# Eight edits around a router's norm, an expert gather, two mixers and a last layer norm in an fp32 kernel on one core

## The chip, the cores and the metric

One core of a Trainium2 chip. The metric is the device time of one execution in microseconds (us), lower is better. Each engine (TensorE or PE, VectorE or DVE, ScalarE or ACT, GpSimd or POOL, SyncE or SP) runs its own list of instructions, and they wait for each other on semaphores.

## The reference, cut to what matters

One vision block with a mixture of experts, then two layers of FFN, mixer, FFN, each with a layer norm behind it, for 512 tokens of 1024 columns. What is computed where the edits are:

```
hf = _modulate(x, sh_f, sc_f)              # rms norm, scale row, shift row
p_g = softmax(t @ rg_w + rg_b)             # 4 groups
e_all = einsum('nd,gde->nge', t, re_w) + re_b   # 4 groups x 4 experts: 20 logits per token in all
...                                        # top group, top 2 experts in it, gates
x = x + g_f * sum over the two experts     # 16 experts, D_EXPERT = 512
for l in range(2):
    x = layernorm(ALPHA * x + 0.5 * swiglu(x))      # D_FF = 2816
    x = layernorm(ALPHA * x + mixer(x))             # conv, recurrence, windowed attention of 8 heads
    x = layernorm(ALPHA * x + 0.5 * swiglu(x))
```

## The kernel before, in words

Tokens are in 4 blocks of 128 rows (`xtok[:, b, :]`). Every large product is done in three fp32r passes: a weight tile of 128x1024 is loaded by SP into a ring of `raw` tiles (`load_tile`, L1646), ScalarE rounds it to a high part (`split_hi`, L1652), VectorE subtracts that for the low part (`split_lo`, L1656), and TensorE multiplies (L1660 to L1662). The order on each engine is written out by hand; nothing plans it.

**Router (block at L1139).** VectorE scales token block b by its root and by the scale row (`scaled`, L1230) and adds the shift row (`shifted`, L1233), one block behind the other. TensorE turns each block into 8 chunks (L1196) when it is ready; the chunks of the last block let ScalarE and VectorE copy `hfT` out of PSUM (L1174, L1242). The 20 logits come out as `[20, 512]`: 8 products with `router_w` stationary and 512 columns moving (L1202; each fp32 product is two passes, so 16 instructions), then ScalarE adds the bias (L1179), four small transposes turn it back (L1206), and VectorE copies the logits (L1269). A long chain of small VectorE operations follows; it gives each token its two expert slots, and the block goes on to the expert products.

**Experts (block at L1367) and gather.** The last rows go out to `expert_rows` in DRAM; ScalarE waits for the store and raises `e_all`, GpSimd waits for it, and the block ends. In the next block (L1840) SP loads the first four weight tiles of the FFN, GpSimd issues 8 indirect gathers of 128 rows (L1850), VectorE splits two weight tiles, then adds the gathered rows to blocks 0 and 1 (`added`, L1864), and TensorE turns these (L1815) and starts the FFN's first products.

**FFN (block at L1928, stages 0, 2, 3, 5).** At its end the first two tiles of the next stage are split ahead (`ahead.tiles`). The second one goes into a ring slot that is free only when the last product of the stage is done. The last two token blocks have their layer norm at the start of the next stage: `ln_sums_dve` (L1768 to L1781), a root on ScalarE (L1786), `ln_finish_dve` (L1791 to L1797), then the transposes of L1815. In the last stage both norms run in the stage, and SP stores the rows.

**Mixer (stages 1 and 4), three blocks.** L2189: input products, 28 of the convolution's taps on VectorE (L2369: two SBUF inputs each), gates. L2446: attention, head by head (scores, maxima, exponentials, transposes, outputs, and `normalised`, L2573), and GpSimd's one product of 128x1024 (L2454), which is the block's first instruction there. L2617: transposes of the attention output (L2685), copies into high and low part (L2628, L2648), the convolution's norm (L2650 to L2657), and the output products.

Of the kernel before, what the change touches and what calls it, by code (L numbers as in the profile page):

```python
# [13 lines left out]
P = 128  # L14
SEQ = 512
# [105 lines left out]
def shared(nc, ctx):  # L121
# [13 lines left out]
    S.w_hi, S.w_lo, S.w_used = sem("w_hi_ready"), sem("w_lo_ready"), sem("w_used")  # L135
    return S

def first_block(nc, ctx0, S, A, stop=None):
# [968 lines left out]
    def scatter(i):  # L1108
# [10 lines left out]
    rbT = sb(rt, "router_b", [20, 1])  # L1119
# [4 lines left out]
    lgT = sb(rt, "logitsT", [20, SEQ])  # L1124
# [12 lines left out]
    q_ld, q_n, q_tr, q_ev, q_ev_v, q_lgT, q_lgT_out, q_lg, q_e1, q_e2, q_m, q_rk, q_x, q_hh, q_slots, q_in, q_xs = [sem("rt_" + n) for n in (  # L1137
        "loaded", "norm", "tr", "evac", "evac_v", "logitsT", "logitsT_out", "logits", "exp_in", "exp_out", "mask", "rank", "ones_set", "rows_hi", "slots", "first_hot", "first_rows")]
    with nc.Block() as block:  # L1139
        @block.sync  # L1140
        def _(sp):
            for d, n in ((rw[:, :, :], "router_w"), (lower[:, :], "before"), (first4[:, :], "first4"), (jrow[:, :], "jrow")):
                sp.dma_start(d, A[n]).then_inc(q_ld, 16)
            sp.dma_start(rbT[0:4, :], A["rg_b"][0].unsqueeze(1)).then_inc(q_ld, 16)
            sp.dma_start(rbT[4:20, :], A["re_b"][0].rearrange("g e -> (g e)").unsqueeze(1)).then_inc(q_ld, 16)
# [4 lines left out]
            sp.wait_ge(q_n, TB)  # L1150
# [4 lines left out]
        @block.gpsimd  # L1155
        def _(pool):
            nc.gpsimd.memset(ones[:, :], 1.0)
            nc.gpsimd.memset(unit16[:, :], 1.0)
            nc.gpsimd.memset(r16[:, 4, 0, :], 0.0)
            pool.drain().then_inc(q_x, 1)  # L1160
            pool.wait_ge(q_slots, 1)
            for i in range(5):
                scatter(i)

        @block.scalar
        def _(act):
# [8 lines left out]
            for b in range(TB):  # L1175
                act.wait_ge(q_n, b + 1)
                nc.scalar.activation(hf_hi[:, b, :], hf[:, b, :], ACT.Copy).then_inc(q_hh, 1)
            act.wait_ge(q_lgT, 1)
            nc.scalar.activation(lgT[:, :], PS[0:20, 0, :], ACT.Identity, bias=rbT[:, 0:1]).then_inc(q_lgT_out, 1)  # L1179
# [12 lines left out]
        def _(pe):  # L1192
            for b in range(TB):
                pe.wait_ge(q_n, b + 1)
# [5 lines left out]
            for kc in range(KC):  # L1200
                pe.wait_ge(q_ev_v if kc % 2 else q_ev, kc // 2 + 1)
                last = nc.tensor.matmul(PS[0:20, 0, :], rw[:, kc, :], hfT[:, kc, :], start=kc == 0, stop=kc == KC - 1)  # L1202
            last.then_inc(q_lgT, 1)
            pe.wait_ge(q_lgT_out, 1)
            for b in range(TB):
                last = nc.tensor.transpose(PS[:, 1, b * 20:(b + 1) * 20], lgT[:, b * P:(b + 1) * P], ident[0:20, 0:20])  # L1206
# [15 lines left out]
        def _(dve):  # L1222
# [12 lines left out]
            for b in range(TB):  # L1235
                dr()
                if b + 1 < TB:
                    scaled(b + 1)
                shifted(b)
# [8 lines left out]
            for b in range(TB):  # L1248
                dve.wait_ge(q_hh, b + 1)
# [19 lines left out]
            V.tensor_copy(lg.rearrange("p s e -> p (s e)"), PS[:, 1, 0:SETS * 4])  # L1269
# [97 lines left out]
    with nc.Block() as block:  # L1367
# [228 lines left out]
    S.ys, S.slot_i, S.gates, S.y_rows = ys, slot_i, gates, raw_more  # L1596
# [30 lines left out]
def second_block(nc, ctx, S, A, out):  # L1627
# [145 lines left out]
    def ln_sums_dve(dve, half):  # L1773
        for b in (2 * half, 2 * half + 1):
            sums(b, 1)
        dve.drain()  # L1776
        for b in (2 * half, 2 * half + 1):
            half_stats(b, 1)
        dve.drain()  # L1779
        for b in (2 * half, 2 * half + 1):  # L1780
# [3 lines left out]
    def ln_root_act(act, s, half):  # L1784
        act.wait_ge(ln_var, 2 * s + half + 1)
        nc.scalar.activation(rstd[:, 2 * half:2 * half + 2], meanvar[:, 2 * half:2 * half + 2, 1], ACT.Sqrt, bias=eps[:, 0:1]).then_inc(ln_rstd, 1)  # L1786

    def ln_finish_dve(dve, s, half, rows_done=None):
        at = slice(2 * half, 2 * half + 2)
# [1013 lines left out]
```

## Time and profile before

| | |
|---|---|
| median of 3 runs | 2616.94 us (2616.81 to 2618.58) |
| the profiled execution's own time | 2617.32 us |
| its span in the profile | 2615.5 us |
| PE busy (matmul) | 2465.8 us, 94% |
| DVE busy | 1412.0 us, 54% |
| ACT busy | 1013.5 us, 39% |
| POOL busy | 54.3 us, 2% |
| instructions | 33377 |

The span runs from the first instruction to the last of one profiled execution; 1.8 us of its own time lie around it. Busy PE counts overlapping matmuls by their modelled ends, so it is not PE at its peak.

### The profile page before, as it was taken

To read this page: it belongs to the slowest core of one execution; us is meant where nothing else is said; L and a number is where in the kernel's file an instruction comes from. 1 tells how busy PE (TensorE), PEld (TensorE's weight loads), DVE (VectorE), ACT (ScalarE), POOL (GpSimd) and SP (SyncE) were. 2 spreads that over 40 slices of the span, in tenths; PEclk is the share of its full clock that TensorE was granted. 3 is DMA by queue.
4 is the path that set the end of the run, shared out by engine and by line. 5 is a ranking of instruction groups with operands and counts; after the bars stand their busy time and mean duration, and the time that the engine had idled before them with its cause. 6 is when DMAs were issued, how large, how long until landed. Compare 5 with 4: busy or idle time off the path is not lost. (4 is left out here: it accounts for less than half of the span.)

```text
span 2615.5 us, 33377 instructions
## 1 busy us (share of the span) xinstructions
PE 2465.8 (94%) x12238; PEld 2051.4 (78%) x12238; DVE 1412.0 (54%) x2055; ACT 1013.5 (39%) x1448; POOL 54.3 (2%) x84
## 2 busy tenths in 40 slices
PE   7998959999699999998999999999999988999998
PEld 4877837888588888786798888888888867988886
DVE  5887578999643332588733323533323786533324
ACT  6345347777422221246332222222222454322211
POOL 0011010000100000000000000000000000000000
PEclk9999979999899999999999999999999999999999
DMA  6764659999643332330333334323323312333332
GB/s 241 284 214 141 258 222 370 402 407 403 255 120 96 96 96 91 99 88 33 97 97 96 96 97 119 91 78 97 97 90 105 92 57 65 97 90 96 97 95 73
DMA packets 310486, 381.62 MB, mean 146 GB/s; under 512 B 14540, under 2 KB 227180, under 8 KB 310262
## 3 DMA queue, kind: packets, MB, share of 16 engines
q1 hardware_dynamic: 300744, 345.10, 39.7%
q0 software_dynamic: 6896, 26.22, 2.6%
q10 hardware_dynamic: 2750, 8.99, 0.8%
q8 instruction: 63, 1.03, 0.2%
q14 instruction: 33, 0.27, 0.0%
HBM read 346.17 MB, written 34.10 MB: 145 GB/s over the span
## 5 line engine op out<-in xcount | busy, mean ns | idle before, releaser
L1656 DVE TENSOR_TENSOR w_part_lo<-w_raw,w_part_hi 128x1024 fp32r<-128x1024 f32 x252 | 308.3, 1225 | 734.3 <-ACT w_part_hi L1652 733.5
L1652 ACT ACTIVATE w_part_hi<-w_raw 128x1024 fp32r<-128x1024 f32 x252 | 266.9, 1062 | 794.5 <-PE PS L1662 760.2
L1660 PE MATMUL PS<-xT_hi,w_part_hi 128*128 128x512 f32 (+1 forms) x1472 | 556.7, 378 | 14.2 <-PEq L1928 8.3
L1661 PE MATMUL PS<-xT_lo,w_part_hi 128*128 128x512 f32 (+1 forms) x1472 | 555.0, 377 | 0.0
L1662 PE MATMUL PS<-xT_hi,w_part_lo 128*128 128x512 f32 (+1 forms) x1472 | 555.0, 377 | 0.0
L1660 PEld LDWEIGHTS PS<-xT_hi,w_part_hi 128*128 128x128 f32 x1472 | 279.8, 190 | 67.8 <-DVE w_part_lo L1656 15.7
L1661 PEld LDWEIGHTS PS<-xT_lo,w_part_hi 128*128 128x128 f32 x1472 | 279.5, 190 | 50.1 <-issue 0.2
L1662 PEld LDWEIGHTS PS<-xT_hi,w_part_lo 128*128 128x128 f32 x1472 | 279.6, 190 | 49.9
L1660 PE MATMUL PS<-w_part_hi,h_hi 128*128 128x512 f32 x576 | 228.1, 396 | 0.0
L1661 PE MATMUL PS<-w_part_lo,h_hi 128*128 128x512 f32 x576 | 227.8, 395 | 0.0
L1662 PE MATMUL PS<-w_part_hi,h_lo 128*128 128x512 f32 x576 | 227.8, 395 | 0.0
L1660 PE MATMUL PS<-xT_hi,h_hi 128*128 128x256 f32 (+1 forms) x512 | 160.0, 312 | 5.8 <-DVE h_lo L1656 5.8
L1661 PE MATMUL PS<-xT_lo,h_hi 128*128 128x256 f32 (+1 forms) x512 | 159.4, 311 | 0.0
L1662 PE MATMUL PS<-xT_hi,h_lo 128*128 128x256 f32 (+1 forms) x512 | 159.3, 311 | 0.0
L1962 ACT ACTIVATE h_hi<-hsum 128x512 f32 (+1 forms) x104 | 59.0, 568 | 200.6 <-DVE hsum L2011 200.6
L1662 PEld LDWEIGHTS PS<-w_part_hi,h_lo 128*128 128x128 f32 x576 | 108.3, 188 | 26.1
L1661 PEld LDWEIGHTS PS<-w_part_lo,h_hi 128*128 128x128 f32 x576 | 108.3, 188 | 26.0
L1660 PEld LDWEIGHTS PS<-w_part_hi,h_hi 128*128 128x128 f32 x576 | 108.3, 188 | 25.9
L1105 DVE TENSOR_TENSOR xT_lo<-expert_w_raw,xT_hi 128x1024 fp32r<-128x1024 f32 x102 | 120.4, 1219 | 9.3 <-ACT xT_hi L1484 9.2
L1484 ACT ACTIVATE xT_hi<-expert_w_raw 128x1024 fp32r<-128x1024 f32 x98 | 103.9, 1060 | 36.8 <-PE PS L171 36.8
L2013 DVE TENSOR_TENSOR h_lo<-hsum,h_hi 128x512 f32 (+1 forms) x104 | 63.5, 611 | 83.0 <-ACT h_hi L1962 83.0
L1660 PEld LDWEIGHTS PS<-xT_hi,h_hi 128*128 128x128 f32 x512 | 98.6, 193 | 12.3 <-DVE h_lo L1656 6.5
(470 smaller groups left out, 4052.4 us busy)
## 6 DMA issues: line engine op xcount, KB each, us to landing
expert_w_raw<-in_w SPq DMA_DIRECT2D x136, 512.0 KB, 7.3
w_raw<-in_ffn_w_gate SPq DMA_DIRECT2D x88, 512.0 KB, 3.8
w_raw<-in_ffn_w_up SPq DMA_DIRECT2D x88, 512.0 KB, 3.8
w_raw<-in_ffn_w_down SPq DMA_DIRECT2D x88, 512.0 KB, 3.8
w_raw<-in_w SPq DMA_DIRECT2D x68, 512.0 KB, 6.3
w_raw<-in_w_in SPq DMA_DIRECT2D x56, 512.0 KB, 4.8
late_raw<-in_w_ada SPq DMA_DIRECT2D x32, 512.0 KB, 5.7
w_raw<-in_w_out SPq DMA_DIRECT2D x24, 512.0 KB, 4.8
```

The lines of the kernel that those rows point to most:

```text
L1105: nc.vector.tensor_tensor(e_wlo(t.slot), e_raw(t.slot), e_whi(t.slot).bitcast(f32), ALU.subtract).then_inc(e_lo, 1)
L1484: nc.scalar.activation(e_whi(t.slot), e_raw(t.slot), ACT.Copy).then_inc(e_hi, 1)
L1652: nc.scalar.activation(t.hi, raw[t.n % 4], ACT.Copy).then_inc(w_hi, 1)
L1656: nc.vector.tensor_tensor(t.lo, raw[t.n % 4], t.hi.bitcast(f32), ALU.subtract).then_inc(w_lo, 1)
L1660: nc.tensor.matmul(out, a[0][a_at], b[0][b_at], start=first, stop=False, skip_group_check=True)
L1661: nc.tensor.matmul(out, a[0][a_at], b[1][b_at], start=False, stop=False, skip_group_check=True)
L1662: return nc.tensor.matmul(out, a[1][a_at], b[0][b_at], start=False, stop=last, skip_group_check=True)
L1962: nc.scalar.activation(h_hi[:, ds(w.i, 1), w.cols], hsum[:, w.two:w.two + 1, 0:w.width], ACT.Copy).then_inc(f["h_hi_ready"], 1)
L2013: V.tensor_tensor(h_lo[:, ds(w.i, 1), w.cols], hsum[:, w.two:w.two + 1, 0:w.width], h_hi[:, ds(w.i, 1), w.cols].bitcast(f32), ALU.subtract ...
```

## The change

Eight edits go together:

1. Router's norm: VectorE scales all four token blocks but adds the shift row to blocks 0 and 2 only; GpSimd adds it to blocks 1 and 3. TensorE, ScalarE and VectorE then take the blocks in the order 0, 2, 1, 3.
2. Router's logits: `hfT` is stationary (128x128), `router_w` moves (20 columns): 32 products, 64 instructions, that give token rows at once. The bias is a row on all partitions, added by VectorE in what was a copy. ScalarE's bias step and four transposes are gone.
3. The 8 gathers move from the block at L1840 to the end of the experts' block, behind `e_all`.
4. The first of block 2's two expert rows is added before the FFN's first chunks are turned, not behind them.
5. From an FFN to the stage behind it (three places), the second tile is split at the start of the next stage, first thing on ScalarE and VectorE, not at the end of this one.
6. The last norm is done for token block 2 and block 3 apart: TensorE does the last six down tiles for block 2, then for block 3.
7. The three blocks of a mixer are one. What was released by the barriers now waits on semaphores: GpSimd's product waits for `gates_out`, the first scores for the last low part.
8. In it the heads run in the order 0, 2, 1, 3, 4, 6, 5, 7; the transposes of the attention output are taken between the last heads, and so are their copies and the splits of the first output tiles. The first output product waits for three low parts, the second for four.

```diff
+    q_sc, q_p = sem("rt_scaled"), sem("rt_norm_odd")
+    EVEN_FIRST = [0, 2, 1, 3]
+
+    def normed(b):
+        return (q_p, q_n)[b % 2 == 0], b // 2 + 1
...
+            for b in (1, 3):
+                pool.wait_ge(q_sc, b // 2 + 1)
+                nc.gpsimd.tensor_tensor(hf[:, b, :], hf[:, b, :], shf_row, ALU.add).then_inc(q_p, 1)
...
             for b in range(TB):
-                last = nc.tensor.transpose(PS[:, 1, b * 20:(b + 1) * 20], lgT[:, b * P:(b + 1) * P], ident[0:20, 0:20])
+                for kc in range(KC):
+                    if b == 0:
+                        pe.wait_ge(q_ev_v if kc % 2 else q_ev, kc // 2 + 1)
+                    last = nc.tensor.matmul(PS[:, 0, b * 20:(b + 1) * 20], hfT[:, kc, b * P:(b + 1) * P], rw[:, kc, :], start=kc == 0, stop=kc == KC - 1)
             last.then_inc(q_lg, 1)
...
+            scaled(1)
+            dr().then_inc(q_sc, 1)
             scaled(0)
-            for b in range(TB):
-                dr()
-                if b + 1 < TB:
-                    scaled(b + 1)
-                shifted(b)
+            dr()
+            scaled(3)
+            shifted(0)
+            dr().then_inc(q_sc, 1)
+            scaled(2)
+            dr()
+            shifted(2)
...
             pool.wait_ge(e_all, 1)
+            for b in range(TB):
+                for k in range(2):
+                    nc.gpsimd.indirect_dma_start(out=raw_more[:, 2 * b + k, :], out_offset=None, in_=ys[:, :], in_offset=bass.IndirectOffsetOnAxis(ap=slot_i[:, k, b:b + 1], axis=0)).then_inc(S.y_in[b], 16)
...
             added(0)
             added(1)
+            added(2, (0,))
             for kc in range(KC):
                 turn_dve(dve, 0, 0, kc)
-            added(2)
+            added(2, (1,))
             added(3)
...
+                        if s - 1 not in MIXERS:
+                            split_lo(T(1))
                         ln_sums_dve(dve, 1)
...
-                        split_lo(ahead.tiles[1])
...
-                        ln_sums_dve(dve, 1)
-                        ln_finish_dve(dve, s, 1, rows_final)
+                        for i in range(2):
+                            dve.wait_ge(*((w_used, T(N_FFN - 1).used) if i else (third_done, 1)))
+                            ln_sums_dve(dve, 1, (2 + i,))
+                            ln_finish_dve(dve, s, 1, rows_final, (2 + i,), i)
...
+                    if final:
+                        for n in range(N_DOWN - 6, N_DOWN):
+                            last = down(n, (2,))
+                        last.then_inc(third_done, 1)
...
+                        down(n, (3,) if final else (2, 3)).then_inc(w_used, 1)
...
+                    pool.wait_ge(m["gates_out"], 2 * l + 2)
+                    nc.gpsimd.tensor_tensor(xc[:, :, :], xc[:, :, :], i_g[:, :, :], ALU.mult).then_inc(m["gated_in"], 1)
...
+                        if u == QH - 1:
+                            pe.wait_ge(m["scores_read"], U + QH - 1)
+                            pe.wait_ge(m["o_out"], U + 4)
+                            o_turn(0)
+                            o_turn(1)
+                        if u == QH:
+                            pe.wait_ge(m["scores_read"], U + QH)
+                            pe.wait_ge(m["o_out"], U + 6)
+                            o_turn(2)
...
+                    pe.wait_ge(m["o_out"], U + QH)
+                    o_turn(3)
...
+                        if u == 6:
+                            split_hi(TO(0))
+                        if u == 7:
+                            y_hi(0)
+                            y_hi(1)
+                    y_hi(2)
+                    y_hi(3)
+                    split_hi(TO(1))
```

## Rows read from the trace of the kernel before

**Rows 1.** what TensorE waited for, whole span (us in all, times, longest us)

```profile
PE PS L1815 <- DVE xtok L1864: 20.3, 1, 20.3
...
PE PS L1660 <- PEq L1928: 8.3, 3, 2.9
PE PS L2685 <- PEq L2446: 6.1, 2, 3.1
```

**Rows 2.** timeline of the router (start us, us, engine, line, operation, xcount, [idle before])

```profile
334.35 2.64 DVE L1230 SCALAR_TENSOR_TENSOR h_ffn<-xtok,sum_of_squares,w_raw 128x1024 f32<-128x1024 f32 x2
...
338.19 1.97 PE L1196 MATMUL PS<-identity,h_ffn 128*128 128x128 f32 x8 [8.00 <-DVE h_ffn L1233]
...
341.94 2.53 DVE L1233 TENSOR_TENSOR h_ffn<-h_ffn,w_raw 128x1024 f32<-128x1024 f32 x2
...
345.15 2.48 DVE L1242 COPY hfT<-PS 128x512 f32<-128x512 f32 x4 [0.67 <-PE PS L1196]
...
354.04 0.24 DVE L1269 COPY r<-PS 128x80 f32<-128x80 f32 x1 [1.32 <-PE PS L1206]
```

**Rows 3.** stretches: busy of PE, PEld, DVE, ACT, POOL, then granted clock, DMA

```profile
334.00:346.00 12.00, 6.70 (x33) 5.58 (x34) 10.80 (x11) 0.96 (x2) 0.29 (x3) 0.57 0.75 275
346.00:354.00 8.00, 7.23 (x20) 1.72 (x18) 6.59 (x11) 6.04 (x9) 0.00 (x0) 1.00 1.03 415
354.00:360.00 6.00, 1.08 (x4) 0.93 (x4) 4.14 (x21) 4.32 (x7) 0.00 (x0) 0.84 0.17 70
```

**Rows 4.** GpSimd beside VectorE: timeline, L458 (ns min/median/max), timeline

```profile
1199.42 2.37 POOL L2454 TENSOR_TENSOR lru_conv_l<-lru_conv_l,gate_i_l 128x1024 f32<-128x1024 f32 x1 [95.08 <-POOLq L2189]
...
L458 POOL CAST xT_lo<-xT_hi x8: 601/612/1664, 179.9 to 185.5; 64x512 fp32r<-64x512 f32 x8
...
186.51 1.64 DVE L571 TENSOR_TENSOR w_raw<-k_tok 128x1024 f32<-128x1024 f32 x1
```

**Rows 5.** timeline, TensorE: fp32 passes, 128 weight columns, two moving

```profile
34.52 1.94 PE L310 MATMUL PS<-cond_sum,five_rows 5*128 5x2 f32 x16
```

**Rows 6.** gather: drain of the block at L1840 (ns), then timeline

```profile
L1840 POOLq DRAIN  x1: 15217/15217/15217, 708.4 to 708.4; - x1
...
704.50 0.40 SPq L1646 DMA_DIRECT2D w_raw<-in_ffn_w_gate  x1
...
705.24 1.00 POOL L1850 DMA_INDIRECT expert_w_raw<-expert_rows,slot_index  x1 [325.90 <-POOLq L1367]
...
708.62 1.06 ACT L1652 ACTIVATE w_part_hi<-w_raw 128x1024 fp32r<-128x1024 f32 x1 [15.94 <-DMA w_raw<-in_ffn_w_gate]
...
719.82 3.67 PE L1815 MATMUL PS<-identity,xtok 128*128 128x128 f32 x16 [20.25 <-DVE xtok L1864]
```

**Rows 7.** timeline behind an FFN: mixer of stage 1, FFN of stage 3

```profile
1113.29 1.97 PE L1815 MATMUL PS<-identity,xtok 128*128 128x128 f32 x16 [0.59 <-DVE xtok L1797]
...
1677.42 1.28 DVE L1797 SCALAR_TENSOR_TENSOR xtok<-xtok,ln_rstd,ln_b_row 128x1024 f32<-128x1024 f32 x1
...
1681.09 1.91 PE L1815 MATMUL PS<-identity,xtok 128*128 128x128 f32 x16
```

**Rows 8.** timeline, VectorE, behind the last product

```profile
2603.85 1.29 DVE L1768 SCALAR_TENSOR_TENSOR xtok<-xtok,PS 128x512 f32<-128x512 f32 x2 [8.16 <-PE PS L1662]
```

**Rows 9.** timeline of the first mixer

```profile
1192.83 2.90 DVE L2369 SCALAR_TENSOR_TENSOR conv_sum_l<-glu_padded_l,mix_small_l,conv_sum_l 128x512 f32<-128x512 f32 x4
...
1193.15 0.68 ACT L2325 ACTIVATE gate_i_l<-PS,mix_small_l 128x512 f32<-128x512 f32 x1
...
1199.34 1.29 DVE L2577 TENSOR_TENSOR conv_sum_l<-conv_sum_l,PS 128x512 f32<-128x512 f32 x2 [0.71 <-PEq L2189]
...
1242.94 0.42 DVE L2573 TENSOR_TENSOR attn_out_l<-PS,row_sum_l 128x256 f32<-128x256 f32 x1 [1.14 <-PE PS L2489]
...
1245.95 3.42 PE L2685 MATMUL PS<-identity,attn_out_l 128*128 128x128 f32 x16 [3.05 <-PEq L2446]
...
1258.09 1.23 DVE L2657 TENSOR_TENSOR xT_lo<-conv_square_l,xT_hi 128x1024 fp32r<-128x1024 f32 x1 [1.60 <-ACT xT_hi L2634]
```

More of the change, by code:

```diff
@@ L135, in shared @@
     S.w_hi, S.w_lo, S.w_used = sem("w_hi_ready"), sem("w_lo_ready"), sem("w_used")
+    S.y_in = [sem(f"y_rows{b}") for b in range(TB)]
     return S
@@ L1866, in added @@
                         dve.drain()
-                last.then_inc(rows_in, 1)
+                if 1 in which:
+                    last.then_inc(rows_in, 1)
             for k in range(2):
@@ L2001, in _ @@
                                 split_hi(ahead.tiles[0])
-                        split_hi(ahead.tiles[1])
                 @block.vector
@@ L2204, in _ @@
                     norm_rows(sp, s)
+                    for n in range(4):
+                        load_tile(sp, Unplaced(TO(0).n + n), mout_src(l, n))
+                    for n in range(4, N_MOUT):
+                        load_tile(sp, TO(n), mout_src(l, n))
+                    ahead.load(sp)
                 @block.gpsimd
@@ L2260, in _, with scores @@
                     last.then_inc(m["taps_done"], 1)
+                    def scores(u):
+                        p, at = OF[u] % 2, 2 * (u % 2)
+                        if u >= 2:
+                            pe.wait_ge(m["scores_read"], U + u - 1)
+                        for b in range(TB):
+                            k0 = P if b == 0 else 0
+                            out, rows, keys = PS[:, at + b // 2, b % 2 * BAND + k0:(b % 2 + 1) * BAND], slice(b * P, (b + 1) * P), slice(b * P - P + k0, (b + 1) * P)
+                            nc.tensor.matmul(out, q_parts[:, OF[u], rows], k_hi[:, p, keys], start=b % 2 == 0, stop=False, skip_group_check=True)
+                            last = nc.tensor.matmul(out, q_parts[:, OF[u], rows], k_lo[:, p, keys], start=False, stop=b % 2 == 1, skip_group_check=True)
+                            if b % 2 == 1:
+                                last.then_inc(m["scores_done"], 1)
@@ new lines, in o_turn @@
+                    def o_turn(k):
+                        kc = O_ORDER[k]
+                        for b in range(TB):
+                            last = nc.tensor.transpose(PS[:, k, b * P:(b + 1) * P], o_tok[:, b, kc * P:(kc + 1) * P], ident[:, :])
+                        last.then_inc(m["otr_done"], 1)
+                    pe.wait_ge(m["evac"], E + N_MIN + 6)
+                    pe.wait_ge(m["q_lo"], 5 * l + 5)
+                    scores(0)
+                    pe.wait_ge(m["gates_out"], 2 * l + 2)
@@ new lines, in _, with out_rows @@
+                    pe.wait_ge(m["o_out"], U + QH)
+                    o_turn(3)
+                    def out_rows(n, blocks, start, stop):
+                        half, kp = n // 4, MOUT_ORDER[n % 4]
+                        t = TO(n)
+                        pe.wait_ge(w_lo, t.made)
+                        if n < 2:
+                            pe.wait_ge(m["y_ready"], l * 4 + n + 3)
+                        if n == 2:
+                            pe.wait_ge(m["conv_ready"], l + 1)
+                        if n == 4:
+                            pe.wait_ge(m["y_ready"], l * 4 + 4)
+                        for b in blocks:
+                            for kk in range(2):
+                                last = product(PS[:, (0 if half else 4) + b, :], XT, (slice(None), 2 * kp + kk, slice(b * P, (b + 1) * P)), (t.hi, t.lo), (slice(None), slice(kk * HALF, (kk + 1) * HALF)),
+                                               n == start and kk == 0, n == stop and kk == 1)
+                        last.then_inc(w_used, 1)
@@ L2338, in _ @@
+                    act.wait_ge(m["o_done"], U + QH)
+                    for n in range(3, N_MOUT):
+                        split_hi(TO(n))
+                    ln_root_act(act, s, 0)
+                    split_hi(ahead.tiles[0])
+                    for kc in range(KC):
+                        turn_act(act, s + 1, 0, kc)
+                        if kc == 3:
+                            split_hi(ahead.tiles[1])
                 @block.vector
```

367 lines of the change are left out of this document (150 added, 217 removed).

## The prediction, made before the changed kernel was run

> **What bounds the kernel now.** I read first what TensorE waited for over the span [rows 1]: it is busy nearly all the time, so an edit is worth what it takes from or adds to the few places where it stands still. The reader is to see three of them: 20.3 us for the gathered expert rows, 8.3 us in three waits at the barrier behind an FFN, 6.1 us in two waits at the barrier before a mixer's output products. Then I read the timelines of those places, of the router and of the end of the program.
>
> In the router a chain over all engines sets the end. VectorE scales and shifts block after block, the last shift is done at 344.47, the copies of the last chunks start at 345.15, and the logits are copied at 354.04 [rows 2]. TensorE had a granted clock of 0.57 of 2.4 GHz on average up to 346, 1.00 up to 354, and 0.84 in the stretch behind it, where it did little [rows 3]: it falls to 1.2 GHz in an idle stretch and rises when work has gone on for a while.
>
> **Router, norm (edit 1).** Removed from VectorE: two shifts of 1.27 (2.53 for two). Left: four scalings of 1.32 and two shifts, 7.8 us with the waits between. Added on GpSimd: two additions of 128x1024 with two SBUF inputs, 2.37 each as its product in the mixer shows [rows 4]. If both engines could read at the same time, the last shift of VectorE would be done near 342.1 and GpSimd's too. But the trace shows that they take turns: the same cast of L458 took 0.61 and, beside a VectorE subtraction with two SBUF inputs, 1.66; and L571, two SBUF inputs behind such a cast, took 1.64 [rows 4], where a VectorE operation of that size takes 1.27 [rows 2]. Every scaling and shift here has two SBUF inputs, and so have both additions of GpSimd. So I add them up: 334.35 + 7.6 + 2 x 2.37 = 346.7 for the last shift, of block 2, which is second in TensorE's order. The Trainium skill has this as a rule that speaks against the edit (SBUF — State Buffer, "SBUF: two separate sides"): a VectorE operation with two SBUF inputs and a GpSimd operation that reads SBUF share a port pair as an exclusive lock; whoever starts first has it for its whole length. The trace agrees.
>
> **Router, order and logits (edits 1, 2).** Block 0 is turned at once; blocks 2, 1 and 3 then stand behind 346.7, 24 transposes in a row. At the low clock eight take 1.97 [rows 2], 0.22 apiece with the length of the last one off. 16 of them go ahead of the last block's: 350.2, and the first copy at 350.7, where before it was 345.15. The four copies of VectorE take 2.48 [rows 2]: 353.3. The products of block 0 keep up with the copies; the 48 passes of the three other blocks come behind. No row has this shape; the nearest has 128 weight columns and two moving, 16 passes in 1.94 [rows 5], 0.115 each. 48 x 0.115 = 5.5. With 0.5 for the last pass, its drain and the hand-over the logits are read at 359.3, against 354.04: **+5.3**. Bounds: with no taking of turns the same sum starts at 342.1, the copies near 345.4, the logits near 354.2, +0.2; at the low clock a pass takes as long as a transpose, 0.22, and adds 48 x 0.105 = 5.0 on top, +10.3. The wider bias row (two loads on SP's queue) and ScalarE's lost bias step cost nothing: TensorE waits for `hfT` later than for any load, and ScalarE is not the last.
>
> **Gather (edits 3, 4).** Before, SP loads from 704.50, the first gather is at 705.24, ScalarE has its first tile at 708.62, and the turning starts at 719.82 [rows 6]. GpSimd's drain in that block lasted from 708.4 to 723.6 [rows 6], which nobody noticed, since VectorE was busy longer. After the edit that drain is in front of a barrier that everybody needs. The gathers start about 1.3 us earlier, at 703.9; eight of them at 1.27 (1.0 busy and 0.3 between) are issued by 714. They move 8 x 512 KB, which alone takes some 11 us, and the drain waits for the landing: the barrier opens near 717.3, 12.9 later than the 704.4 of before. Then SP loads, ScalarE has a tile 4 us later (721.3), the high and low parts of two tiles are ready at 724.8, and only then VectorE adds four rows (5.3, at 1.3 each [rows 2]), since the splits stand before them in its list: the turning starts at 730.2, +10.4. Half of block 2's addition (1.3) is now taken before the chunks, where VectorE would wait for ScalarE anyway; it is gone behind them, where VectorE sets the end of the block: -1.3. Sum **+9.1**. Bounds: if the drain waits only until the last gather is issued, the barrier opens at 714.5, +6.3; if the gathers land as slowly as before, +11.
>
> **Behind the FFNs (edit 5).** TensorE no longer waits for its last tile's split: it goes on 2.4 us earlier at each of three places. But behind it VectorE has the same list as before: it starts the sums of the norm at the same time as now, since the split that stood before the barrier now stands behind it. In the mixers TensorE waited 0.59 for the normalised rows before it turned them [rows 7], so nothing is gained; instead it stands still for 4.7 us there, falls to the low clock and pays 1.5 when it resumes, +1.5 twice (bounds 0 and 3.4 for the pair). In stage 3 VectorE has the rows at 1678.70 and TensorE turned them at 1681.09 [rows 7]: -2.3. Sum **+0.7**.
>
> **Last norm (edit 6).** Behind the last product VectorE had sums of 1.29, statistics as long, and four operations of 1.28. Block 2's share is now done beside the products of block 3: half of the sums and of the statistics (1.3) [rows 8] and two operations of the four (2.6): **-3.9**. The products are as many as before.
>
> **Mixers (edits 7, 8).** The barrier at L2189 cost VectorE 0.71 [rows 9]; that goes. But GpSimd's product, held back by that barrier, now starts when the gates are out, at 1193.9, between taps of the convolution on VectorE with two SBUF inputs [rows 9]. It takes its turn of 2.37 [rows 4] from the chain that the first scores wait for: +2.37 - 0.65 = +1.7. At the end, outputs are read by 1243.36; then came two splits, the barrier, and 16 transposes from 1245.95 that took 3.42 [rows 9]: the products started near 1249.1. Now only the last four transposes and one low part come behind: 1244.6, -4.5. The convolution's norm, done at 1259.3 [rows 9], comes only 3.1 earlier, and the third product needs it: back 0.8. Sum per mixer -2.0, **-4.0** for two. Bounds: -8.7 without turns, -2 if the new transposes delay the last heads.
>
> **Sum.** 5.3 + 9.1 + 0.7 - 3.9 - 4.0 = **+7.2** on the profiled execution's own 2617.3: 2624.5; the median lies 0.4 below that execution, so I predict **2624.1**. About 0.2%, some 5.2 us, is what a measurement of this kernel can tell from no change.
>
> **Rivals.** (a) *No taking of turns between GpSimd's additions and VectorE* (not slower): 0.2 + 9.1 + 0.7 - 3.9 - 8.7 = -2.6, 2614.3. For it: both cases in the trace are of casts, and the mixer's product ran beside VectorE unharmed, though that read PSUM. It decides if the norm's last shift comes before 344.5. (b) *The gathers don't hold the block*: they go out early and VectorE finds the rows waiting, -1.4 - 1.3 in place of +9.1, in all -4.6, 2612.3. 
> **How the numbers follow.** Forecast 0.62, (a) 0.14, (b) 0.07, (c) 0.12, other 0.05. The range goes from (a) to a little above (c): 2614 to 2631. The forecast's own range is 2620 to 2629. Slower by over 0.2%: four fifths of the forecast and (c), 0.63; within: the rest, (a), half of (b), 0.28; faster 0.09.
>
> **What would show it.** GpSimd's first addition from about 335.8 taking 3.5 us or more, a scaling of VectorE over 2 us, logits near 359; SP's first FFN load near 717 and the turning near 730; TensorE waiting more than 4 us before the turning in the mixers; the last VectorE operation 8.6 behind the last product's start of sums falling to 4.7; a tap of 3 us near 1196. A first FFN load before 710 or equal-length additions of 2.4 would prove the sum wrong.

## The result, and the profile after

The changed kernel took **2631.50 us** (median of five runs, 2631.28 to 2632.48) against 2618.20 for the kernel before in the same comparison (2616.81 to 2620.28): ratio 1.0051, interval 1.0039 to 1.0064. It is 13.3 us slower. The forecast was 2624.1, with 2614 to 2631: the sign was right, the forecast change of +7.2 is little more than half of the measured one, and the range missed the time by 0.5 us. Of the 7.4 us between forecast and measurement 1.3 are not the change's: the kernel before took 2618.20 here, and the forecast started from its 2616.94. The profiled executions stand 14.8 us apart in their spans (2615.5 and 2630.3).

The instrument for finding where time went is a table of landmarks that both kernels have: the start of one operation at the edge of each stage, from the timelines. Each difference belongs to one stretch, and beside it stands what the prediction's terms gave for it.

| stretch, ended by the start of | before | after | longer by | predicted |
|---|---|---|---|---|
| router's reciprocal (VectorE) | 334.10 | 335.59 | +1.5 | 0 |
| logits read (VectorE) | 354.04 | 361.89 | +6.4 | +5.3 |
| last expert rows taken from PSUM (VectorE) | 699.69 | 706.05 | -1.5 | 0 |
| turning of the gathered rows (TensorE) | 719.82 | 740.74 | +14.6 | +10.4 |
| turning of the second half, stage 0 | 743.02 | 763.28 | -0.7 | -1.3 |
| turning in the first mixer | 1113.29 | 1133.94 | +0.4 | 0 |
| its first scores | 1199.34 | 1224.34 | +4.4 | +3.2 |
| turning behind that mixer | 1288.98 | 1310.18 | -3.8 | -3.7 |
| turning at the end of stage 3 | 2030.33 | 2051.34 | -0.2 | -2.3 |
| turning in the second mixer | 2051.38 | 2073.17 | +0.8 | 0 |
| its first scores | 2138.14 | 2162.34 | +2.4 | +3.2 |
| turning behind that mixer | 2229.32 | 2247.53 | -6.0 | -3.7 |
| end of VectorE's last operation | 2612.49 | 2627.28 | -3.4 | -3.9 |
| sum | | | +14.8 | +7.2 |

TensorE's waits, summed over the program (us in all, times, longest), against [rows 1]:

```profile
PE PS L1835 <- DVE xtok L1878: 34.8, 1, 34.8
PE PS L1205 <- DVE h_ffn L1240: 14.4, 2, 11.5
...
PE PS L1835 <- DVE xtok L1817: 8.0, 3, 3.6
PE PS L2306 <- DVE k_lo_l L2577: 7.3, 2, 3.8
...
PE PS L1674 <- PEq L1944: 3.9, 3, 1.4
```

The reader sees most of the change here. The wait for the gathered rows grew by 14.5. The waits at the barriers behind the FFNs shrank from 8.3 to 3.9, as edit 5 wanted. In their place three waits, 8.0 us in all, stand in front of the turning in the stage behind, where TensorE had waited 0.59 us in the first mixer [rows 7]. What the list can't show is work that runs longer at a lower clock.

**The router**, against [rows 2] (start, duration, engine, line, operation):

```profile
335.84 6.18 DVE L1237 SCALAR_TENSOR_TENSOR h_ffn<-xtok,sum_of_squares,w_raw 128x1024 f32<-128x1024 f32 x3
...
337.24 2.34 POOL L1171 TENSOR_TENSOR h_ffn<-h_ffn,w_raw 128x1024 f32<-128x1024 f32 x1 [1.39 <-DVEq L1242]
...
343.28 2.35 POOL L1171 TENSOR_TENSOR h_ffn<-h_ffn,w_raw 128x1024 f32<-128x1024 f32 x1 [3.70 <-DVEq L1247]
...
343.29 3.42 DVE L1237 SCALAR_TENSOR_TENSOR h_ffn<-xtok,sum_of_squares,w_raw 128x1024 f32<-128x1024 f32 x1
346.79 1.23 DVE L1240 TENSOR_TENSOR h_ffn<-h_ffn,w_raw 128x1024 f32<-128x1024 f32 x1
...
352.26 9.60 PE L1213 MATMUL PS<-router_w,hfT 128*128 128x20 f32 x64
...
361.89 0.24 DVE L1280 TENSOR_TENSOR r<-PS,router_b 128x80 f32<-128x80 f32 x1 [2.71 <-PE PS L1213]
```

The scaling at 343.29 started 0.01 behind GpSimd's addition and took 3.42 in place of 1.28: it lay still for 2.1 us. The second of the three scalings from 335.84 on started with GpSimd's first addition at 337.24 and took 3.42 as well. GpSimd's additions took 2.34 and 2.35, as alone [rows 4]. The Trainium skill says the same (SBUF — State Buffer, "Who interferes with whom"): issue order decides who blocks, and the second one blocks wholly. The trace agrees but for 0.2 us: a wait for the whole addition and then 1.28 would be 3.6. The prediction expected it to be GpSimd that is held at first (an addition of 3.5 us); VectorE was, both times, and the sum is the same: the last shift came 12.4 behind the reciprocal where the sum had 12.6.

TensorE's clock in the logits (busy time of PE, PEld, DVE, ACT, POOL, then granted clock, DMA), against [rows 3]:

```profile
346.00:350.00 4.00, 1.93 (x9) 1.93 (x10) 1.94 (x2) 0.00 (x0) 0.00 (x0) 0.50 1.03 415
350.00:354.00 4.00, 3.99 (x31) 3.70 (x29) 2.38 (x4) 2.48 (x5) 0.00 (x0) 0.89 1.03 410
354.00:358.00 4.00, 4.00 (x35) 3.92 (x35) 3.89 (x9) 4.00 (x5) 0.00 (x0) 0.96 0.74 294
358.00:362.00 4.00, 3.85 (x19) 3.74 (x18) 1.29 (x3) 3.47 (x4) 0.00 (x0) 0.50 0.00 0
```

It rose to 2.4 GHz during the transposes and fell back to 1.2 GHz near 358 while the passes of 20 columns ran without a gap, 3.85 us busy in 4. From 354 to 358 a pass took 0.114 us (35 in 4.00), from 358 on 0.20 (19 in 3.85). That is rival (c) in part, in the last of the passes.

**The gather**, against [rows 6] (GpSimd's drain in ns, then the timeline):

```profile
L1378 POOLq DRAIN  x1: 15671/15671/15671, 710.2 to 710.2; - x1
...
710.39 0.99 POOL L1422 DMA_INDIRECT expert_w_raw<-expert_rows,slot_index  x1 [323.05 <-ACTq L1549]
...
719.20 0.94 POOL L1422 DMA_INDIRECT expert_w_raw<-expert_rows,slot_index  x1 [0.30 <-issue]
...
726.07 0.40 SPq L1660 DMA_DIRECT2D w_raw<-in_ffn_w_gate  x1
...
731.45 1.06 ACT L1666 ACTIVATE w_part_hi<-w_raw 128x1024 fp32r<-128x1024 f32 x1 [32.41 <-DMA w_raw<-in_ffn_w_gate]
...
740.74 3.68 PE L1835 MATMUL PS<-identity,xtok 128*128 128x128 f32 x16 [34.81 <-DVE xtok L1878]
```

The barrier that closes the experts' block opened 5.8 us behind the last issue. The four other engines stood until 726. The trace also has the landing of each gather, and it is the landing that the drain follows: the last gather landed at 725.35 and the drain ended at 725.84. In the kernel before these were 723.22 and 723.59, and in runs 1, 2 and 8 below the drain ended 0.3 to 0.5 us behind the last landing too. SyncE's drain doesn't wait like this. In the kernel before it lasted 0.12 us, while the four FFN loads that SyncE had issued landed between 708.60 and 724.40:

```profile
L1840 SPq DRAIN  x1: 124/124/124, 708.5 to 708.5; - x1
```

**The mixer**, against [rows 9]:

```profile
1216.46 4.84 DVE L2564 SCALAR_TENSOR_TENSOR conv_sum_l<-glu_padded_l,mix_small_l,conv_sum_l 128x512 f32<-128x512 f32 x4
...
1217.55 2.54 POOL L2252 TENSOR_TENSOR lru_conv_l<-lru_conv_l,gate_i_l 128x1024 f32<-128x1024 f32 x1 [94.81 <-ACTq L2466]
```

The taps took 4.84 in place of 2.90, since GpSimd's product had moved in among them.

At the mixer's end, the last read of the outputs and the first output product (kernel before, then changed kernel):

```profile
1249.40 0.47 PE L1660 MATMUL PS<-w_part_hi,xT_hi 128*128 128x512 f32 x1
```

```profile
1268.82 0.42 DVE L2665 TENSOR_TENSOR attn_out_l<-PS,row_sum_l 128x256 f32<-128x256 f32 x1 [0.38 <-PE PS L2330]
...
1269.99 0.47 PE L1674 MATMUL PS<-w_part_hi,xT_hi 128*128 128x512 f32 x1
```

The product starts 0.75 us behind the last read in both mixers, where it had started 6.04 behind it (1243.36 to 1249.40 in the first).

### The profile page after: what moved, and what is told of

The parts are those of the page before. It is cut to its first block and busy times, and to the rows that moved or that the text cites. A ratio compares the mean times of both kernels' runs of the same rounds, so it can differ in the third digit from the quotient of the medians.

```text
span 2630.3 us, 33436 instructions
## 1 busy us (share of the span) xinstructions
PE 2465.8 (94%) x12282; PEld 2054.4 (78%) x12282; DVE 1417.1 (54%) x2054; ACT 1011.0 (38%) x1448; POOL 57.9 (2%) x86
## 5 line engine op out<-in xcount | busy, mean ns | idle before, releaser
L1674 PEld LDWEIGHTS PS<-xT_hi,h_hi 128*128 128x128 f32 x512 | 98.5, 192 | 12.6 <-DVE h_lo L1670 6.8
```

What stands on the lines that cost most here:

```text
L1674: nc.tensor.matmul(out, a[0][a_at], b[0][b_at], start=first, stop=False, skip_group_check=True)
```

## The experiments

Eleven kernels, each timed in 5 to 12 executions beside 15 to 23 of the kernel before. The changed kernel is in none of these comparisons: "nearer to the kernel before" sets a run's distance against the changed kernel's 13.3. Each interval is 4 to 7 us wide, so the medians alone can't settle an effect of 1 to 3 us.

Three things vary between the traces, whatever the edit. With both router edits the logits are read 26.3 us behind the reciprocal (changed kernel, and the first run below) or 28.8 to 29.0 (five of the runs below): in the latter the clock rises later in the transposes (the first copy comes after 16.4, not 15.9) and falls earlier in the passes. With neither edit they are read after 19.8 to 21.3. The first expert rows come 67.3 to 71.7 behind the logits, in the kernel before 69.4. And in the mixers the same wait of TensorE lowers its clock in some executions and not in others (run 6). So a verdict is read from the stretch where the edit acts, and the median has to agree.

| run | median | before beside it | ratio, interval |
|---|---|---|---|
| gathers back in the next block | 2615.8 | 2619.1 | 0.9990, 0.9981 to 0.9999 |
| four gathers early, four late | 2627.0 | 2619.1 | 1.0028, 1.0017 to 1.0040 |
| norm on VectorE alone | 2625.0 | 2619.1 | 1.0022, 1.0013 to 1.0032 |
| old form of the logits | 2631.2 | 2619.1 | 1.0045, 1.0031 to 1.0059 |
| second tile split ahead (mixers) | 2628.9 | 2618.1 | 1.0036, 1.0023 to 1.0049 |
| gap filled with idle transposes | 2629.8 | 2618.1 | 1.0043, 1.0030 to 1.0056 |
| GpSimd's product late | 2625.4 | 2618.1 | 1.0027, 1.0017 to 1.0037 |
| additions ahead of the splits | 2624.8 | 2618.1 | 1.0027, 1.0019 to 1.0036 |
| every costly part taken back | 2598.0 | 2618.2 | 0.9922, 0.9908 to 0.9935 |
| last norm alone, on the kernel before | 2613.2 | 2618.2 | 0.9981, 0.9972 to 0.9991 |
| as the ninth, product at the gates | 2607.2 | 2618.2 | 0.9956, 0.9942 to 0.9969 |

**1. Gathers back in the next block.**

```diff
@@ experts' block, gpsimd
             pool.wait_ge(e_all, 1)
-            for b in range(TB):
-                for k in range(2):
-                    nc.gpsimd.indirect_dma_start(...)
@@ next block
+        @block.gpsimd
+        def _(pool):
+            for b in range(TB):
+                for k in range(2):
+                    nc.gpsimd.indirect_dma_start(...)
```

> The changed kernel with the eight gathers back in the first block of the second half, all else as changed. Theory A (the experts' block cannot close before GpSimd's gathers have landed): the first load of an FFN tile comes again within 1 us of the last experts' work, about 20 us earlier than in the changed kernel less the 6 us that the router still costs, the turning of the rows 14.5 us earlier; 2617.5 us in all, equal to the kernel before within 2 us. Rival B (the gathers go out while the expert rows are still being written and are slowed by those writes, wherever they stand): half or less comes back, 2624 us or more, with gathers that still take over 12 us from first issue to last landing.

The same drain, and SP's first load:

```profile
L1378 POOLq DRAIN  x1: 303/303/303, 710.7 to 710.7; - x1
...
711.24 0.40 SPq L1657 DMA_DIRECT2D w_raw<-in_ffn_w_gate  x1
```

From the last expert rows to the turning it took 20.13 us, as before the change (20.13); the changed kernel took 34.69. Theory A holds, and rival B is out: all of the 14.6 us came back. The router's loss is still in this kernel, yet it is 3.3 us faster than the kernel before: edit 6 and the mixers' gain, with 2.7 us less from the turning to the second half's turning (edit 4 and the clock, 0.84 in this stretch against 0.78).

**2. Half of the gathers.** As run 1, with blocks 0 and 1 left early and blocks 2 and 3 moved.

> The changed kernel with four gathers (token blocks 0 and 1) at the end of the experts' block and four in the next. Theory A, with a price per gather: four fewer issues of 1.25 us each before the barrier, and 2 MB less to land; the first FFN tile is loaded 5 to 7 us earlier than in the changed kernel, 9 to 11 us after the first gather instead of 15.7, and the turning is as much earlier; 2625.5 us. Rival C (a fixed price of the wait on GpSimd, however many gathers there are): the first load comes as late as now within 1.5 us, 2630 us or more. Rival B: about 2629 us.

```profile
L1378 POOLq DRAIN  x1: 10318/10318/10318, 712.7 to 712.7; - x1
...
723.29 0.40 SPq L1660 DMA_DIRECT2D w_raw<-in_ffn_w_gate  x1
```

10.3 us for four, 15.7 for eight: 5.0 us plus 1.34 per gather. That is an issue of 1.25 each and a tail behind the last, 5.3 us with four and 5.8 with eight. Rival C (a fixed price) is out; a fixed part exists. The median is 5.4 nearer to the kernel before than the changed kernel's.

**3. Norm on VectorE alone, new logits.** VectorE's list of the kernel before, no addition on GpSimd, `EVEN_FIRST = [0, 1, 2, 3]`.

> The changed kernel with the router's four shifts back on VectorE, in the old order of blocks, and the new form of the logits kept. Theory A (turns at the SBUF port cost 2.1 us, and two blocks of transposes more stand behind the last shift): the last shift is done 10.4 us after the router's block starts, not 12.5, the first copy 11.1 after it, not 16.0; 4.9 us less, 2626.6 us. Rival D (the new form of the logits is the costly part, the norm next to nothing): under 2 us less, 2630 us.

```profile
342.21 2.54 DVE L1235 TENSOR_TENSOR h_ffn<-h_ffn,w_raw 128x1024 f32<-128x1024 f32 x2
...
346.95 10.57 PE L1208 MATMUL PS<-router_w,hfT 128*128 128x20 f32 x64
```

From the reciprocal (334.37) the last shift was done after 10.4, the first copy came after 11.3 (changed kernel 15.9), the logits after 23.2 (26.3; before 19.9). So the norm costs 4.6 up to the copies; the new logits cost 2.9 from there (11.9 against 9.0), and more alone than with the new norm, since the clock fell earlier: 64 passes in 10.57. The total came down by more (from 13.3 over the kernel before to 5.9); 3.0 us of that lie in the first mixer, which the edit doesn't touch: TensorE's clock stayed up there behind the same wait (run 6).

**4. Old form of the logits, new norm.** The 16 passes of 512 columns, ScalarE's bias and the four transposes are back.

> The changed kernel with the old form of the logits (20 weight columns, 512 moving, bias on ScalarE, four transposes back) and the new norm kept. Theory A: the copies start as late as in the changed kernel, and from there the old form takes 8.9 us to the logits as before, the new one took 10.4; 1.5 us less, 2630 us. Rival D: the old form brings 5 us back, 2626.5 us.

The logits came 25.6 behind the reciprocal, 9.2 behind the first copy; 0.7 less than in the changed kernel, 3.3 less than in the executions where the clock fell early. The median is 1.2 nearer to the kernel before, which by itself tells nothing. The passes of 512 columns kept it, in the stretch where those of 20 lost it:

```profile
358.00:362.00 4.00, 3.09 (x11) 0.76 (x9) 2.51 (x4) 1.87 (x3) 0.00 (x0) 1.00 0.00 1
```

Runs 3 and 4 together: edit 1 alone costs 5.6 us to the logits, edit 2 alone 3.3, both 6.4 to 9.0. Neither part of the router's change pays, and rival D is wrong: the norm is the larger part.

**5. Second tile split ahead of the barrier, mixers only.**

```diff
@@ ffn, end of scalar and of vector
+                        if s + 1 in MIXERS:
+                            split_hi(ahead.tiles[1])
@@ mixer, start
-                    split_hi(T(1))
```

> The changed kernel with the second tile of a mixer split ahead of the barrier again, as before the change (between two FFN stages it stays behind it). Theory G (TensorE starts early, then stands 3.6 us before the turning, and pays for it at the low clock): the wait before the turning falls below 1 us in both mixers, from the turning to the first scores 2.0 us less in the first mixer and 1.2 less in the second, and the turning itself 0.5 earlier; 3.5 to 4.5 us less in all, 2628 us where the changed kernel has 2632 beside the kernel before at 2619. Rival H (VectorE's list sets the mixer's first half, wherever the split stands): less than 1 us, 2631.5 us.

The turning came 0.8 us earlier in both mixers, and from it to the first scores 2.6 and 1.7 less than in the changed kernel: 5.9 us in the trace. The median shows 2.5, for this execution reached the last expert rows 5.2 later, before the edit acts. The wait before the turning fell to 0.48 and 0.47. Theory G holds; it had put the earlier turning at 0.5. The 0.8 show what the changed kernel does: the split lies behind the barrier, in front of VectorE's sums.

**6. The gap filled.** To tell the clock from the order of the work, TensorE does idle work where it stood.

```diff
                     for u in range(3):
                         unit(u)
+                    for _ in range(28):
+                        nc.tensor.transpose(PS[:, 4, 0:P], ident[:, :], ident[:, :])
                     transposes(pe, s, 1)
```

> The changed kernel with 28 idle transposes of the identity on TensorE ahead of the mixers' turning (3.1 us of work at the full clock, into a bank that is written over), so that it doesn't stand still there; nothing else is moved. Theory G: the 16 transposes take 2.0 us in place of 3.7, and the products behind them run at 0.12 from the start; 2.0 to 2.5 us less to the first scores in the first mixer, over 1 us in the second, 2628.5 us in all. Rival H: the same time as the changed kernel within 1 us, 2632 us, the transposes being quicker and the wait behind them longer.

The turning of the first mixer, in the changed kernel and then with the gap filled:

```profile
1133.94 3.67 PE L1835 MATMUL PS<-identity,xtok 128*128 128x128 f32 x16 [3.62 <-DVE xtok L1817]
```

```profile
1134.86 3.22 PE L2273 MATMUL PS<-identity 128*128 128x128 f32 x28
1138.64 1.97 PE L1835 MATMUL PS<-identity,xtok 128*128 128x128 f32 x16 [0.56 <-DVE xtok L1817]
```

The granted clock there, in the same kernel (last column but two):

```profile
1134.86:1138.10 3.24, 3.22 (x30) 2.98 (x28) 3.17 (x3) 1.53 (x2) 0.00 (x0) 1.00 0.38 90
1138.60:1142.60 4.00, 3.96 (x35) 3.97 (x36) 3.58 (x6) 1.54 (x4) 0.00 (x0) 1.00 1.14 310
```

Nothing but idle work was added, and from the turning to the first scores it took 2.5 and 1.6 us less (87.9 and 87.6 in place of 90.4 and 89.2). The median is 11.7 over the kernel before, 1.6 nearer than the changed kernel's, and doesn't decide between the two theories; the traces do, for chance made the same test. Seven kernels (changed kernel, runs 1 to 4, 7 and 8) have this wait, of 3.5 to 3.6 us, in both mixers. In eleven of the fourteen cases the clock fell and the 16 transposes took 2.4 to 3.7 us. In three it stayed up, as here in run 3:

```profile
1130.68 1.97 PE L1826 MATMUL PS<-identity,xtok 128*128 128x128 f32 x16 [3.54 <-DVE xtok L1808]
```

Leaving out run 7, whose edit acts before the scores, the first scores came 87.3 and 87.4 us behind the turning where the clock stayed, and 89.0 to 90.4 where it fell. So the wait itself costs nothing, and the cause is the clock behind it, shown.

These rows also bear on a rule: the Trainium skill (TensorE: Matmul & The Clock Gate, "Part 4: PE-mode transpose") says that the full clock doesn't engage for transposes. Here TensorE did 44 transposes and nothing else from 1134.9 to 1140.6 at a granted clock of 1.00. In the router of the changed kernel the clock even rose while only transposes ran: it was 0.50 from 346 to 350 and 0.89 from 350 to 354, and the first pass came at 352.26. The measurement decides.

**7. GpSimd's product held back.**

```diff
                     pool.wait_ge(m["gates_out"], 2 * l + 2)
+                    pool.wait_ge(m["q_lo"], 5 * l + 5)
```

> The changed kernel with GpSimd's product of the mixer started only when the low parts of the keys are done, so that it no longer lies beside the last convolution taps. Theory I (the port is taken from the taps): the four operations of the last two taps take 2.9 us in place of 4.8, the first scores are 1.9 us earlier in both mixers, and nothing is lost behind them; 3.8 us less, 2628 us. Rival J (VectorE isn't what the first scores wait for, or the product is then missed by the scan): the taps are quicker, but the scores come at the same time, or the end of the heads is later by as much; 2632 us.

```profile
1221.40 2.90 DVE L2565 SCALAR_TENSOR_TENSOR conv_sum_l<-glu_padded_l,mix_small_l,conv_sum_l 128x512 f32<-128x512 f32 x4
```

The taps are back at 2.90, TensorE's wait for the keys' low part fell from 3.75 to 1.82 in the first mixer. To the first scores it took 2.0 and 3.7 less, from there to the next turning 1.2 less and 0.3 more; the median is 6.0 nearer to the kernel before. Rival J is out. But it is more than the 3.8 of theory I, and 1.5 of the 3.7 are not the edit's: in the second mixer the clock stayed up at the turning, ahead of the product. The 1.2 less behind the first scores are the clock too, as runs 9 and 11 show.

**8. Additions ahead of the splits** in VectorE's list of the next block.

> The changed kernel with VectorE adding the gathered rows before it makes the low parts of the first two FFN tiles. Theory A: the rows have all landed when the barrier opens, so the four additions fill the wait for the tiles; the turning comes 0.3 us before the first high part of a tile, 9 us earlier than in the changed kernel, and the first products 6 to 7 us earlier, 2625.5 us. Rival K (the rows haven't landed when the barrier opens; it waits for the issues only, and VectorE would now wait for the gathers): the first addition starts over 2 us after the first load of an FFN tile, and less than 3 us are gained, 2630 us.

```profile
726.46 6.41 DVE L1878 SCALAR_TENSOR_TENSOR xtok<-expert_w_raw,gates,xtok 128x1024 f32<-128x1024 f32 x5 [18.84 <-PEq L1378]
```

Five additions without a wait between them, the first 0.06 behind SP's first load: all rows had landed when the barrier opened (the last at 725.68, the drain ended at 726.17). Rival K is out. The turning came 9.4 us earlier, the one of the second half 7.2, the median 6.6. Part of edit 3's loss lay in VectorE's list: with the rows already there, the additions should not stand behind splits that wait for a load.

**9. Every costly part taken back.** Runs 1, 3, 4, 5 and 7 in one kernel.

> The changed kernel with every part taken back that the runs so far showed to cost: the norm's shifts on VectorE and the old form of the logits, the gathers in the next block, the mixers' second tile split ahead of the barrier, GpSimd's product held until the keys' low parts are done. Kept: half of block 2's addition ahead of the turning, the split behind the barrier between two FFN stages, the last norm by single blocks, one block for each mixer with the new order of heads. If the parts add up: last norm -3.6, from the first scores to the turning behind each mixer -3.8 and -5, the barrier inside the mixers -0.7 twice, the rest -1 to -2; about 15 us less than the kernel before, 2603 us beside 2618.5. If the parts only worked together with what was taken back (the taps and the clock make up for each other), 2610 us or more.

20.1 us faster than the kernel before, where the parts were to give 15. The traces stand 18.1 apart: 13.2 of it lie between the first scores and the turning behind the two mixers, where 8.8 were expected, 3.8 in the last norm, 2.1 behind the turning of the gathered rows. Of the 13.2, 5.3 per mixer are the earlier output product; the heads are 1.3 and 1.4 shorter than in the kernel before.

**11.** The same, with GpSimd's product at the gates.

> The same as the kernel with every costly part taken back, but GpSimd's product starts at the gates as in the changed kernel. The port's turn alone, twice, away from the low clock: the first scores 1.9 us later in each mixer than in its sister run, 2607 us if that has 2603. If the gain in the run with the late product came from the clock of TensorE, the two differ by less than 1 us.

The stretch behind the first scores, run 9 (two mixers), then run 11:

```profile
1200.00:1208.00 8.00, 7.07 (x34) 4.54 (x34) 7.53 (x26) 3.67 (x15) 2.37 (x1) 1.00 0.00 0
...
2131.00:2139.00 8.00, 6.87 (x32) 4.37 (x33) 7.50 (x27) 4.12 (x14) 2.38 (x1) 1.00 0.00 0
```

```profile
1202.70:1210.70 8.00, 7.57 (x27) 5.26 (x27) 5.38 (x16) 2.27 (x9) 0.00 (x0) 0.61 0.00 0
...
2140.00:2148.00 8.00, 6.87 (x29) 4.55 (x30) 6.04 (x20) 2.27 (x9) 0.00 (x0) 0.79 0.00 0
```

With the product among the taps TensorE stood 3.8 and 3.6 us before the first scores and began the heads at 1.2 GHz; with the product late it stood 1.8 and 1.4 and kept 2.4. From the turning in the mixer to the one behind it, run 11 took 4.4 us more in the first mixer and 5.0 in the second, 9.3 in all, and the medians differ by 9.1. The expectation had 3.8 if the port alone counts and under 1 if the clock alone does; it is neither, both count. In the first mixer 1.9 lie ahead of the first scores, as the port's turn, and 2.5 behind them. There run 11 has nothing of GpSimd's beside the heads, and run 9 has the whole product (2.37), so the port can't be the cause; the clock is: behind the longer wait the heads begin at 1.2 GHz. In the second mixer 3.8 lie ahead of the first scores and 1.1 behind. Of the 3.8, 1.7 stand at the turning already, where run 11's clock fell behind a wait of 1.98 (0.49 in run 9), 2.1 about the taps. The edit isn't the reason for that wait: in the 21 us ahead of the turning run 11 had a granted clock of 1.00 and run 9 of 0.92, so TensorE was done earlier in run 11 and stood longer. The kernel before, too, fell to 1.2 GHz at its first scores, behind a wait of 2.38 at its barrier (0.79 in the 8 us from there, in both mixers).

**10. Last norm alone**, edit 6 on the kernel before.

> The kernel before with the last norm by single blocks and nothing else. The step as predicted, with what the changed kernel's trace showed: from the turning ahead of the last FFN to the end 3.4 to 3.9 us less, 2614.8 us beside 2618.5. Rival: the six products of block 2 taken out of their pairs cost TensorE as much (24 products behind shorter loads of weights), under 1 us less.

3.8 us less from the last FFN's second turning to the end, 5.0 in the median, whose interval (2.4 to 7.3 us) holds both. The rival is out.

## Why the prediction was right or wrong

**What it got right.** That TensorE's few waits price every edit, that the change as a whole loses, and by which parts: gather first, router second. Rival (a), no taking of turns, is refuted by the 3.42 us scaling; rival (b), gathers that don't hold the block, by the drain of 15.7 us. Their own deciding points said so: the last shift was done at 348.02, not before 344.5, and the first FFN load came at 726.07, not before 706. The figure of rival (a) has a slip: the same sum from 342.1 gives 354.7 and +0.7, not +0.2.

**Router, +5.3 predicted, +6.4 measured.** The norm was sized within 0.2 us. The term that was too small is the 48 passes at 0.115 [rows 5]. The row was a good one: at the high clock a pass took 0.114. But the clock fell behind 358, a pass then took 0.20, and the 64 passes took 9.60, 0.150 each. Rival (c) named this and had a chance of 0.12; in five of the seven profiled executions with both edits the clock fell earlier and the logits came some 2.6 us later still. The wrong step is "the mean up to 346 is 0.57" as evidence against (c): that the clock rises in the transposes is no evidence that it stays in the passes behind them.

**Gather, +9.1 predicted, +13.9 measured: the largest miss.** The mechanism was right, two sizes were off. The barrier was put 12.9 us later and came 15.2 later. The step that failed is "the barrier opens near 717.3": it took eight gathers as limited by their bytes, 13.4 us from the first issue, which leaves 3.3 from the last issue to the barrier, where 5.8 passed. The first gather landed 4.2 us behind its issue, the last landed 10.8 behind the first, and with 0.7 more to the first load that makes 15.7. From the first load to the turning the sum had 12.9 and it took 14.7: the tile reached ScalarE 5.4 behind its load, not 4, and the two splits took 4.1, not 3.5.

**Behind the FFNs, +0.7 predicted, about +4 measured.** The step that failed is "it starts the sums of the norm at the same time as now": the split began only when the barrier had opened, and the sums came 0.8 later in each stage (run 5 took it back). The low clock was put at 1.5 per mixer and cost 2.5 and 1.6 (run 6); that it comes at all was likely, not certain (eleven of fourteen). In stage 3 the turning came 1.5 earlier, but VectorE, 0.8 late, then held TensorE for 1.0 at the products behind it; of the -2.3 only -0.2 was left at the stage's end.

**Last norm, -3.9 predicted, -3.4 and -3.8 measured** (changed kernel, run 10): right.

**Mixers, -4.0 predicted.** The port's turn (+1.7) was right: +1.9, shown by runs 7 and 11. From the last read of the outputs to the first output product the sum had 4.5 less, and it was 5.3 less in both mixers. Of the 0.8 to be given back behind it 0.6 was, in the first mixer (from the first output product to the turning 40.2, before 39.6). In the second 0.6 was gained there (40.2, before 40.8), as the kernel before did its first output products at a granted clock of 0.50. The heads took 0.9 more in the first mixer and 0.1 less in the second. So the whole stretch from the first scores, put at -3.7 each, gave -3.8 and -6.0. That the clock falls behind the first scores in either kernel was not in the sum; run 9 against run 11 shows it to be worth 2.5 and 1.1 us.

So +7.2 became +14.8: gather 4.8 short, behind the FFNs 3.3, router 1.1, last norm 0.5, the port 0.4, against 2.4 that the mixers' ends gave more. That the total is not further off is luck in part: these 2.4 stand against the other misses. That the profiled executions lie 1.5 apart already at the router, and again 1.5 the other way in the experts, is variation of the execution and cancels.

## What to carry to other kernels

A wait is priced by its length and by the clock behind it: where TensorE stands before a chain of small products, look at the granted clock of the next stretch before calling a wait cheap. A DMA moved to the end of a block is free only if the engine that issues it may leave the block before the data land; ask what the barrier waits for. Here GpSimd had to wait for its gathers, and SyncE left while its loads were on their way. GpSimd's work with SBUF inputs belongs where VectorE reads PSUM or stands idle, and one more wait is enough to put it there: moved there, the product took 2.37 us and the taps 2.90 again (run 7).

## What the runs showed of the hardware

- A block's barrier waits for GpSimd's indirect DMAs to land: drain of 0.30 us with none outstanding, 10.3 with four, 15.7 with eight (512 KB each), and each time it ended 0.3 to 0.5 us behind the last landing. SyncE's drain of 0.12 us (kernel before, at 708.5) ended with three of its four loads still to land, the last at 724.40.
- Passes of 20 moving columns, back to back, didn't hold 2.4 GHz (0.50 granted in 358 to 362, TensorE 3.85 of 4 us busy), and a pass went from 0.114 to 0.20 us; passes of 512 did, and so did 128-column transposes (runs 4 and 6).
- Before the first scores TensorE idled 1.8 and 1.4 us in run 9 and kept 2.4 GHz; after 3.6 to 3.8 us (changed kernel, run 11) it fell to 1.2 each time, and so it did after 2.4 us (kernel before, run 10). After 1.8 us it is not safe: in run 7 it kept 2.4 GHz in the first mixer and fell in the second (0.50 in 2162 to 2164). Before the turning it fell in eleven of fourteen waits of 3.5 to 3.6 us, in one of two of 1.98 us (run 11), and in none of the ten under 0.7 us. What decides between stays open.
- A VectorE operation with two SBUF inputs that starts 0.01 us behind a GpSimd addition of 2.35 us took 3.42 in place of 1.28.
